# Two transformer blocks on eight cores: the order of the work around w_out, the ada steps, the FFN's panels, the keys' products and the expert gathers

## The diff under test

The stream's order changes: the second ada panel now lies before the b_diff blocks, and gate and up of a round are one panel of 512 columns in two blocks of four row chunks. TensorE multiplies the second ada panel before b_diff. VectorE gates the second branch before it subtracts w_out's first panel. The ada steps at w_out go from 4 to 2, at k2 from 2 to 3, at scores from 1 to 2. The silu signals `silu_done`, and the turn of a round stands between the two halves of the next round's panel. The g1 row's products and the first quarter of the second key block's products take the place of 16 warming products ahead of the turn of the normed x, with the block's subtraction earlier by one place; VectorE copies the g1 row out there. The gathers of v lag those of u by two runs instead of one.

```diff
@@ -175,18 +175,17 @@
         panel(("gate", j), "w_in", D, o + 1536 + 512 * j, 512, True)
-    panel(("ada", 0, 0), "ada_w", D, 0, 512, False)
-    for name in ("b_mla", "b_diff"):
+    for (p, h), name in zip(((0, 0), (0, 1)), ("b_mla", "b_diff")):
+        panel(("ada", p, h), "ada_w", D, D * p + 512 * h, 512, False)
         for j in range(2):
             panel((name, j), "w_" + name, 512, 512 * j, 512, True)
-    for p, h in ((0, 1), (1, 0), (1, 1)):
-        panel(("ada", p, h), "ada_w", D, D * p + 512 * h, 512, False)
+    for h in range(2):
+        panel(("ada", 1, h), "ada_w", D, D + 512 * h, 512, False)
     for j in range(2):
...
         if u < N_FFN:
-            panel(("w_gate", u), "w_gate", D, FU * u, FU, True)
-            panel(("w_up", u), "w_up", D, FU * u, FU, True)
+            panel(("gate_up", u), "w_gate_up", D, 2 * FU * u, 2 * FU, True)
         if u >= 1:
@@ -204,14 +203,14 @@
 ADA_USE = ("dv", "uq", "ukv", "gate")
-ADA_POINTS = {"branches": 1, "merged": 1, "w_out": 4, "ffn": 2, "mix": 0, "k2": 2, "scores": 1, "soft": 0, "out": 2, "wq": 3, "picked": 3}
+ADA_POINTS = {"branches": 1, "merged": 1, "w_out": 2, "ffn": 2, "mix": 0, "k2": 3, "scores": 2, "soft": 0, "out": 2, "wq": 3, "picked": 3}
...
 assert len(RUN_OF) == N_PICKS
-GATHERS = [(w, k) for n in range(N_RUNS + 1) for w, r in (("u", n), ("v", n - 1)) if 0 <= r < N_RUNS for k in RUNS[r]]
+GATHERS = [(w, k) for n in range(N_RUNS + 2) for w, r in (("u", n), ("v", n - 2)) if 0 <= r < N_RUNS for k in RUNS[r]]
@@ -320,6 +319,7 @@
         hid_hi_done = Events(sem("hid_hi_done"), [(u,) for u in range(N_FFN)])
+        silu_done = Events(sem("silu_done"), [(u,) for u in range(N_FFN)])
         ada_done = Events(sem("ada_done"), ADA_STEPS)
@@ -705,10 +705,10 @@
             turn(("o_diff",), [(o_diff[:, c * P:(c + 1) * P], c * HALO) for c in range(4)], od_scaled.at())
+            own_panel(("ada", 0, 1), c_cols, c_ready)
             for j in range(2):
                 whole(token_panel(("b_diff", j), Pair(o_T.hi[:, 4:8, :], o_T.lo[:, 4:8, :]), [freed("o_diff")] * 4, (HALO_T,)))
-            for p, h in ((0, 1), (1, 0)):
-                own_panel(("ada", p, h), c_cols, c_ready)
+            own_panel(("ada", 1, 0), c_cols, c_ready)
             for j in range(2):
@@ -733,12 +733,11 @@
             for u in range(N_FFN + 1):
-                if u < N_FFN:
-                    whole(token_panel(("w_gate", u), hn, hn_in, (HALO_T,), warming=6 if u == 0 else 0))
+                halves_of_u = token_panel(("gate_up", u), hn, hn_in, (HALO_T,), warming=6 if u == 0 else 0) if u < N_FFN else iter(())
+                next(halves_of_u, None)
                 if u >= 1:
-                    turn(("hid", u - 1), [(hid[(u - 1) % 2][:, c * P:(c + 1) * P], c * HALO) for c in range(FU // P)], freed("w_up", u - 1, 0))
-                if u < N_FFN:
-                    whole(token_panel(("w_up", u), hn, hn_in, (HALO_T,)))
+                    turn(("hid", u - 1), [(hid[(u - 1) % 2][:, c * P:(c + 1) * P], c * HALO) for c in range(FU // P)], freed("gate_up", u - 1, 0))
+                whole(halves_of_u)
                 if u >= 1:
@@ -801,20 +800,26 @@
             k_bank = [take("k2_ctx", c) for c in range(4)]
-            for n, i in enumerate(span["k2",]):
+
+            def context_keys(n, columns):
+                i = span["k2",][n]
                 kb = plan[i].kc
...
                     pe.wait_ge(*wait)
-                    for c in range(4):
+                    for c in columns:
                         for k in range(kb):
...
                             ins.then_inc(*fills("k2_ctx", c))
-                if n == 0:
-                    for j in range(2):
-                        turn(("mix", j), [(xs_ffn[HALO_T, (4 * j + c) * P:(4 * j + c + 1) * P], c * HALO) for c in range(4)], (act_scaled if j == 0 else dve_scaled).at("mix"), warming=16 if j == 0 else 0)
+
+            context_keys(0, range(4))
+            gate_row("g1")
+            context_keys(1, range(0, 1))
+            for j in range(2):
+                turn(("mix", j), [(xs_ffn[HALO_T, (4 * j + c) * P:(4 * j + c + 1) * P], c * HALO) for c in range(4)], (act_scaled if j == 0 else dve_scaled).at("mix"))
+            context_keys(1, range(1, 4))
             for c in range(4):
@@ -851,7 +856,6 @@
                 turn(("na_turn", g), [(na_probs[g][:, r], n * P) for n, r in enumerate(KEYS2)], na_probs_done.at(g))
-            gate_row("g1")
             for g in range(HG):
@@ -1058,13 +1062,14 @@
             round_halo(o_T.hi[:, 4:8, :], "o_diff", scale=col("subln", 0))
+            copy_out(ada_rows[0][1], psum("ada", 0, 1)[:, :], "ada", 0, 1)
+            hi_until(("w_out", 0), -1)
+            copy_out(ada_rows[1][0], psum("ada", 1, 0)[:, :], "ada", 1, 0)
+            for j in range(2):
+                round_halo(merged_T.hi[:, 4 * j:4 * j + 4, :], "merged", j)
             hi_until(("w_out", 0), 0)
-            for p, h in ((0, 1), (1, 0)):
-                copy_out(ada_rows[p][h], psum("ada", p, h)[:, :], "ada", p, h)
-            for j in range(2):
-                round_halo(merged_T.hi[:, 4 * j:4 * j + 4, :], "merged", j)
             copy_out(ada_rows[1][1], psum("ada", 1, 1)[:, :], "ada", 1, 1)
-            hi_until(("w_gate", 0), 1)
+            hi_until(("gate_up", 0), 0)
@@ -1081,11 +1086,11 @@
                 if u < N_FFN:
-                    hi_until(("w_gate", u + 1) if u + 1 < N_FFN else ("w_up", u), 0)
+                    hi_until(("gate_up", min(u + 1, N_FFN - 1)), 0)
                     if u >= 2:
-                        act.wait_ge(*freed("w_up", u - 2, 0))
-                    act.wait_ge(*full("w_gate", u, 0))
-                    e.activation(silu[u % 2], psum("w_gate", u, 0)[HALO_T, 0:FU], ACT.Silu).then_inc(*gives("w_gate", u, 0))
+                        act.wait_ge(*freed("gate_up", u - 2, 0))
+                    act.wait_ge(*full("gate_up", u, 0))
+                    e.activation(silu[u % 2], psum("gate_up", u, 0)[HALO_T, 0:FU], ACT.Silu).then_inc(*silu_done.inc(u))
                     hi_until(("down", u), 0)
@@ -1421,16 +1426,17 @@
                 e.tensor_tensor(merged[:, c], psum("b_mla", j, 0)[HALO_T, :], gates[:, c], ALU.mult).then_inc(*gives("b_mla", j, 0))
-            blocks_until(("w_out", 0), 0)
             for j in range(2):
...
                 e.tensor_tensor(merged[:, c], bank, merged[:, c], ALU.add).then_inc(*gives("b_diff", j, 0))
+            blocks_until(("w_out", 0), -1)
+            for j in range(2):
+                halo_rest(merged_T.lo[:, 4 * j:4 * j + 4, :], merged_T.hi[:, 4 * j:4 * j + 4, :], "merged", j)
+            blocks_until(("w_out", 0), 0)
             ada_chunks(ada_at_point["branches"])
-            for j in range(2):
-                halo_rest(merged_T.lo[:, 4 * j:4 * j + 4, :], merged_T.hi[:, 4 * j:4 * j + 4, :], "merged", j)
             ada_chunks(ada_at_point["merged"])
@@ -1443,7 +1449,7 @@
             scale_second_half("ffn", HALO_T, xA, xs_ffn)
-            blocks_until(("w_gate", 0), 0)
+            blocks_until(("gate_up", 0), -1)
             for j in range(2):
@@ -1451,18 +1457,8 @@
-            blocks_until(("w_up", 0), 0)
-
-
-            for p, names in enumerate(PARTS_PE):
-                dve.wait_ge(*full("ada_T", p))
-                for s, name in enumerate(names):
-                    ins = e.tensor_copy(mcol[name], psum("ada_T", p)[:, s:2 * DC:2])
-                ins.then_inc(*gives("ada_T", p))
-                dve.wait_ge(*freed("ada_T", p))
-                for name in names:
-                    mod_columns(name, p)
-            mods()
+            blocks_until(("gate_up", 0), 0)
+
@@ -1470,21 +1466,26 @@
                 if u < N_FFN:
-                    blocks_until(("w_gate", u + 1) if u + 1 < N_FFN else ("w_up", u), 0)
-                if u + 1 < N_FFN:
-                    blocks_until(("w_up", u + 1), 0)
-                if u < N_FFN:
-                    dve.wait_ge(*freed("w_gate", u, 0))
+                    blocks_until(("gate_up", min(u + 1, N_FFN - 1)), 0)
+                    dve.wait_ge(*silu_done.at(u))
                     if u >= 2:
                         dve.wait_ge(*full("hid", u - 2))
-                    dve.wait_ge(*full("w_up", u, 0))
-                    e.tensor_tensor(hid[u % 2], psum("w_up", u, 0)[HALO_T, 0:FU], silu[u % 2], ALU.mult).then_inc(*gives("w_up", u, 0))
+                    dve.wait_ge(*full("gate_up", u, 0))
+                    e.tensor_tensor(hid[u % 2], psum("gate_up", u, 0)[HALO_T, FU:2 * FU], silu[u % 2], ALU.mult).then_inc(*gives("gate_up", u, 0))
                     blocks_until(("down", u), 0)
...
                     e.tensor_tensor(h_parts.lo[:, :, HALO:N_KEYS2], h_T[:, :, HALO:N_KEYS2], h_parts.hi[:, :, HALO:N_KEYS2].bitcast(F32), ALU.subtract).then_inc(*h_split.inc("ctx"))
-                    blocks_until(("k2",), -1)
+                    blocks_until(("k2",), 0)
                 ada_chunks(ada_at_point["ffn"][u - 1:u] if u else ())
```

(30 more changed lines are left out.)

## What the kernel has to compute

```python
# first block
merged = g_mla * (o_mla @ w_branch_mla) + g_diff * (o_diff @ w_branch_diff)
x = x + merged @ w_out
hn = rmsnorm(x, norm_ffn_g)
x = x + (silu(hn @ w_ffn_gate) * (hn @ w_ffn_up)) @ w_ffn_down      # 1024 -> 2816 -> 1024
x = rmsnorm(x, norm_final_g)
# second block
mod_x = silu(c) @ ada_w + ada_b                  # sh1, sc1, g1, sh2, sc2, g2
mod_c = silu(c_ctx) @ ada_w + ada_b
hx, hc = rmsnorm(x) * (1 + sc1) + sh1, rmsnorm(ctx) * (1 + csc1) + csh1
p, q, k, v = split(hx @ w_in); kc, vc = hc @ w_in[:, kv_cols]
x = x + g1 * (concat(pool(p), attention(q, k, v, kc, vc)) @ w_out)
h2 = rmsnorm(x) * (1 + sc2) + sh2
experts, g = two_level_top16(h2 @ w_q, sub_keys) # 8 heads, 16 experts each, of 16384
a = gelu(h2 . u[experts])                        # gathered rows of 1024 floats
x = x + g2 * sum((g * a) * v[experts])
return rmsnorm(x, final_g)
```

## Baseline

| | before |
|---|---|
| time, median of 3 (range) | 501.01 us (500.81 to 502.35) |
| profiled execution, its own time | 501.51 us |
| its span, slowest core (all cores) | 499.7 us (489.8 to 499.7) |
| PE, DVE, ACT, POOL busy | 391.0, 318.9, 212.1, 124.4 us |
| DMA moved | 147.91 MB, 296 GB/s on average |
| chain that ended last | PE 47%, issue 14%, DMA 12%, POOL 11%, DVE 9%, ACT 6% |
| FFN rounds | about 186 to 283 us of the span |
| u and v gathers issued | 371 to 457 us of the span |
| landing of an ada load, 100 to 200 us (min, median, max) | 7.1, 9.9, 14.1 us |

### Its profile

The page is one execution under the profiler, slowest core; times in us unless marked ns, Lnnn a source line. Parts: engine busy times, 40 slices in busy tenths (PEclk is TensorE's granted clock), DMA queues, the critical chain, the costliest instruction groups (busy, mean ns, idle before and its releaser), DMA issues.

```text
span 499.7 us, 5736 instructions; the slowest of 8 cores (489.8 to 499.7 us)
## 1 busy us (share of the span) xinstructions
PE 391.0 (78%) x2151; PEld 272.5 (55%) x2151; DVE 318.9 (64%) x554; ACT 212.1 (42%) x296; POOL 124.4 (25%) x163
## 2 busy tenths in 40 slices
PE   4699997999768949999999999999963434347470
PEld 3687865766434739988989785686642000010020
DVE  1758537888856469988797855706486884443342
ACT  3559128775734257576877835401322000000001
POOL 5013940100400100000000000002128778884000
PEclk8789998999996959999999999999995756576777
DMA  7999999999999997999999999957919999999910
GB/s 147 360 340 330 355 333 310 308 328 312 341 285 318 351 361 223 349 333 342 351 348 344 323 353 275 348 214 233 320 37 312 322 341 323 307 334 312 328 77 11
DMA packets 28571, 147.91 MB, mean 296 GB/s; under 512 B 3432, under 2 KB 3464, under 8 KB 17664
## 3 DMA queue, kind: packets, MB, share of 16 engines
q1 hardware_dynamic: 13968, 95.73, 56.7%
q0 software_dynamic: 14192, 51.12, 31.5%
q10 hardware_dynamic: 384, 0.70, 0.5%
HBM read 147.40 MB, written 0.13 MB: 295 GB/s over the span
## 4 chain that ended last, share of the span: by engine, by line
PE 47%; issue 14%; DMA 12%; POOL 11%; DVE 9%; ACT 6%; SPq 0%; DVEq 0%; POOLq 0%; ACTq 0%
PE bank L575 27%; POOL sb_tile L1813 9%; PE bank L751 6%; DMA sb_tile<-peer_u,sb_expert 5%; DMA sb_raw<-stream 5%; PE bank L793 3%; DVE sb_lo L1255 3%; ACT sb_hi L945 2%; PE bank L546 2%; DMA sb_ada<-ada_wT 2%; PE bank L602 2%; POOL sb_stat L1716 1%; PE bank L811 1%; DVE sb_ada_junk L1224 1%; PE bank L681 1%
## 5 line engine op out<-in xcount | busy, mean ns | idle before, releaser
L1255 DVE TENSOR_TENSOR sb_lo<-sb_raw,sb_hi 128x2048 fp32r<-128x2048 f32 (+2 forms) x65 | 144.3, 2240 | 24.9 <-ACT sb_hi L945 24.6
L945 ACT ACTIVATE sb_hi<-sb_raw 128x2048 fp32r<-128x2048 f32 (+2 forms) x65 | 120.5, 1876 | 18.1 <-DMA sb_raw<-stream 17.7
L919 PE MATMUL bank<-sb_tile,sb_spread 128*32 128x512 f32 x128 | 44.4, 891 | 58.0 <-DMA sb_tile<-peer_v,sb_expert 39.4
L1663 DVE CUSTOM_DVE_ANT_0 sb_dot_junk<-sb_tile,sb_h_rep 128x1024 bf16<-128x1024 f32 x32 | 39.0, 1224 | 46.1 <-DMA sb_tile<-peer_u,sb_expert 45.9
L919 PEld LDWEIGHTS bank<-sb_tile,sb_spread 128*32 128x32 f32 x128 | 6.0, 132 | 93.6 <-issue 45.6
L1768 POOL DMA_DIRECT2D sb_ada<-ada_wT x32 | 17.4, 544 | 141.3 <-DVE sb_mod L1224 141.3
L1224 DVE CUSTOM_DVE_ANT_0 sb_ada_junk<-sb_ada,sb_c_rows 128x1024 bf16<-128x1024 f32 x32 | 38.8, 1229 | 10.9 <-DMA sb_ada<-ada_wT 10.3
L575 PE MATMUL bank<-sb_hi,sb_hn_hi 128*96 128x256 f32 x176 | 43.4, 285 | 0.0
L1716 POOL TENSOR_TENSOR sb_stat<-sb_stat 128x1 f32<-128x1 f32 (+3 forms) x13 | 12.6, 975 | 121.4 <-DVE sb_stat L1270 121.4
L575 PE MATMUL bank<-sb_hi,sb_hn_lo 128*96 128x256 f32 x176 | 42.6, 280 | 0.0
L575 PE MATMUL bank<-sb_hi,sb_xnT_hi 128*96 128x512 f32 (+3 forms) x96 | 38.7, 406 | 2.1 <-ACT sb_hi L945 1.2
(11 more groups left out here) (360 smaller groups left out, 697.4 us busy)
## 6 DMA issues: line engine op xcount, KB each, us to landing
sb_raw<-stream SPq DMA_DIRECT2D x84, 1024.0 KB, 14.6
sb_ada<-ada_wT POOLq DMA_DIRECT2D x32, 512.0 KB, 9.5
sb_raw<-stream SPq DMA_DIRECT2D x4, 576.0 KB, 15.1
sb_raw<-stream SPq DMA_DIRECT2D x2, 768.0 KB, 18.2
sb_ctx<-ctx SPq DMA_DIRECT2D x1, 1024.0 KB, 9.5
sb_keys_T<-keys_T SPq DMA_DIRECT2D x1, 1024.0 KB, 14.0
sb_xB<-x ACTq DMA_DIRECT2D x1, 512.0 KB, 7.4
sb_xA<-x SPq DMA_DIRECT2D x1, 512.0 KB, 7.2
```

The source lines that it names most:

```text
L919: ins = e.matmul(acc[h][g * OWN:(g + 1) * OWN, :], spread[:, k, :], tile[:, h * 512:(h + 1) * 512], start=k < HB, stop=k >= N_PICKS - HB)
L945: e.activation(hi_flat(i), raw_flat(i), ACT.Copy).then_inc(hi_done, 1)
L1255: e.tensor_tensor(lo_flat(i), raw_flat(i), hi_flat(i).bitcast(F32), ALU.subtract).then_inc(lo_done, 1)
L1663: e.tensor_tensor_reduce(dot_junk[k % 2], tile, h2_rep, 1.0, 0.0, ALU.mult, ALU.add, dots[:, k:k + 1]).then_inc(*u_dotted.inc(k))
```

## Expected

Waits in VectorE's program order were taken to bound the kernel between the branch products and the FFN's norm. Terms: 12.8 + 1.3 + 1.8 + 0.1 - 2.4 + 2.3 - 2 = 13.9 us gained, so 487 us, 8 in 10 between 481 and 494.

## Timing with the edit

Change in run time: -1.0%.

In 20 executions each, the changed kernel took 499.11 us (median; 494.21 to 519.28) and the kernel before, beside it on the same chips, 505.85 us (500.81 to 517.42). The medians contain executions in which part of the chip ran at a lower clock; the ratio leaves them out: 0.9895, with a 95% interval of 0.9865 to 0.9925. That is 5.3 us off 501.0 us (3.8 to 6.8), near 495.7 us. The prediction was 487 us with a range of 481 to 494.

The account below looks back on a forecast made before the run.

Parts of the forecast that it names:

- The gated sum of the branches (merged) ready earlier, and two ada steps fewer before the addition to x: Before the FFN: merged ready near 144 us, four ada steps instead of six, addition to x near 165, 12.8 us earlier.
- The ring of weights runs low in the FFN: Near the FFN's end: weights come at about 345 GB/s against 366 eaten after a 12 us earlier start; minus 2 us.
- strongest way to no gain: Transfers bound the middle from 140 us on, 13 us are waited away, moved ada steps cost 2.4: 503 us; slower 0.03.
- Gate and up as one panel of 512 columns: FFN: 24 products at the 512-wide pace take 5.54 us instead of 5.66; 11 rounds give 1.3 us.
- The g1 row's products and the keys' in a gap of TensorE: Norm's gap: g1 row leaves the path, 1.8 us; second key block's quarter gains 1.4, its subtraction costs about 1.3.
- two ada steps moved behind the FFN: Second block's attention: two ada steps of 1.2 us each join it, minus 2.4 us.
- The last u rows land two gathers earlier: Tail: last products, 2.20 us behind the last spread, need to wait only for their own rows; 2.3 us gained.

## Looking back

### Why the prediction was right in its first step and wrong in its size

**The cause of the measured outcome.** The branch part brings the addition to x 13.4 us forward on the average core, and the supply of weights takes most of it back: the FFN grows from 99.0 to 108.8 us. With the branch and ada part alone, without any other part of the change, the FFN grew to 108.0 us and the kernel was 1.2% faster than before (ratio 0.9881), as fast as with the whole change. With the transfers of the down weights cut to a quarter the changed kernel's FFN took 101.8 us and its sums came 7.9 us earlier, while the same cut in the kernel before moved its FFN by 0.9 us. So before the change the wait in front of the FFN had not been lost time as a whole: the ring of nine blocks filled in it.

**The gated sum of the branches (merged) ready earlier, and two ada steps fewer before the addition to x.** The prediction had the addition to x 12.8 us earlier, held by the load of the fourth ada step; measured on the average core 13.4. On the slowest core the last add of merged started at 141.2 us (forecast: ready near 144), and the addition came at 162.8 (forecast 165), behind an ada load that kept VectorE waiting for 4.28 us. This step was right, though one of its readings was not: in the kernel before the products of the second branch ended at 142.0 us, not near 139, where only their first half did.

**The ring of weights runs low in the FFN, for which the prediction took off 2 us.** This is the term that failed. The FFN lost 9.8 us, of which 7.0 came back when the transfers were made lighter. The rows to size it were there: TensorE's 33 blocks of 1.05 MB in 98 us ask for 353 GB/s, the context, its gain row and the ada loads come on top, and the profile before shows 313 to 344 GB/s at a DMA share of 0.95 to 1.00. A deficit like that can be paid only from what lies in the ring when the FFN begins, and the ring was full only because the FFN began late: with the earlier start three blocks fewer had come in by then (43.0 MB of the stream, not 46.2). If the transfers never pause, the FFN's end can come forward by about the time that they had stood idle before, and not by the whole earlier start. On the slowest core that was some 4 us (0.16 and 0.05 of two stretches of 20 us), and its FFN ended 4.6 us earlier; on the average core 3.2 us of the FFN, and 3.5 were gained. The Trainium skill, DMA: Bandwidth & Descriptors, section Specifications, gives a limit of about 358 GB/s for each core from HBM, half of its stack's 716. The trace agrees over the whole FFN, where the average core moved 328 GB/s before and 336 after, but not in every slice: the page of the kernel before has slices of 12.5 us at 360 and 361 GB/s. The prediction's strongest way to no gain was this mechanism: it took three quarters of the 13.4 us, not all of it.

**Gate and up as one panel of 512 columns, 1.3 us.** Not gained. With the weights in short supply the 512-wide products had nothing to win: the FFN took 108.8 us with them and 108.0 without, a difference within the scatter of 1 us. With light transfers the rounds ran in 8.48 us where the kernel before took 8.60, which is the 0.12 us a round that was forecast, but the FFN was 3.7 us longer than in the kernel before with the same light transfers (101.8 against 98.1). The chain puts about 4.3 us of that at the first round, where silu has to wait for both halves of the panel. That place was read from the chain and not tested by itself.

**The g1 row's products and the keys' in a gap of TensorE (1.8 and 0.1), and two ada steps moved behind the FFN (minus 2.4).** From the FFN's end to the first gather the whole change gains 0.7 us where these three make minus 0.5. With the branch and ada part alone this stage took 1.2 us more than before and 1.9 more than with the whole change. So the steps seem to cost half of what was forecast; single executions differ by up to 1 us here, and the split is no surer than that.

**The last u rows land two gathers earlier, 2.3 us.** Not gained, and here the mechanism was wrong: with the v rows back at one run behind the u rows, the average core's sums came at 477.5 us, against 477.3. The last dot product does come 2.9 us earlier with the longer lag, but the end hangs on the last v row, and the same 64 tiles must come in before it. The last gathered packet came 110.9 us after the first gather before, 111.4 with the whole change, 111.0 with the v rows one run behind, and the gating of the sums followed 1.5 to 2.1 us after it on every core. The prediction's own row showed the wait: TensorE's last products in the kernel before (at 483.47 us) had waited for v rows, not for the spread of the weights. Moving the warming products out of the way of the last picks changed nothing on the average core (9.0 us from the last dot product to the gating, 8.9 with the whole change).

The sum on the average core: 13.4 minus 9.8, plus 0.7, minus 0.6, and 0.1 lost between the addition and the FFN make 3.6 us at the gating, from one profiled execution of each kernel; the timed runs show 5.3 us (3.8 to 6.8) for the slowest core.

### What to carry to other kernels

Before counting a wait as a gain, ask what fills up during it: if the next stage eats faster than the transfers bring (here 353 against some 340 GB/s), an earlier start is paid back in that stage, and only transfer time that stood idle can be won. The check is quick: bytes of the stage over its engine time, against the GB/s of rows whose DMA share is 1. And a term for an order of transfers at the end should be read from when the last bytes land: an order that brings one input earlier brings another later.

### What the runs showed of the hardware that had not been expected

With all eight cores streaming, a core's transfers at a DMA share of 0.99 to 1.01 moved 320 to 349 GB/s in the changed kernel's stretches from 170 to 285 us, and the gathers of 4 KB rows moved 314 to 336 GB/s in stretches of 20 us from 400 to 460 us before. A full share is thus no fixed number of bytes. At the end of the gathers the 16 DMA engines did not finish together: on the slowest core of the kernel before their share fell from 0.90 (472 to 474 us) over 0.44 (476 to 478) to 0.06 (482 to 484), one engine alone, and one tile landed every 1.26 us until 484.6 us. So a low DMA share at the end doesn't say that nothing waits for a transfer. TensorE's granted clock was 1.00 (2.4 GHz) from 190 to 285 us even where its busy time fell to 17.23 of 20 us between blocks, so the starved FFN was not slowed by the clock as well.
